# Sixteen adaLN terms moved from a transformer's first attention turn to its output projection, with the FFN gate's broadcasts put together and the last heads' low halves on GpSimd

### What does this kernel compute?

```python
def second_block(x, c, ctx, c_ctx, ...):
    sh1, sc1, g1, sh2, sc2, g2 = adaln(c, w_ada, b_ada)      # split(silu(c) @ w + b, 6)
    csh1, csc1, ... = adaln(c_ctx, w_ada, b_ada)
    h = modulate(rms_norm(x, norm_mix_g), sh1, sc1)          # x * (1 + scale) + shift
    hc = modulate(rms_norm(ctx, norm_mix_g), csh1, csc1)
    y = neighbourhood_attention(h, hc, ...)                  # 16 heads of 128, then @ w_o
    x = x + g1 * y
    hf = modulate(rms_norm(x, norm_ffn_g), sh2, sc2)
    x = x + g2 * conv_ffn(hf, ...)                           # silu(gate) * up, width 5504
```

### What does the change do?

- The adaLN terms are shifted by one sum. Turn 0 has 16 terms instead of 32, in units 7 to 11 (`FIRST_TERMS` instead of `FIRST_TAIL`), and one reduction, at unit 11. Turns 1 to 7 have 32 as before: in slots 0 to 7 the second sum of the turn before, in slots 8 to 11 their own first one. The 16 terms that are left over stand in units 11 to 18 of the output projection, their reduction on TensorE behind unit 16. GpSimd's loads of the weight blocks are shifted in the same way.
- The gate's four broadcasts on TensorE stood behind projection units 11, 13, 15 and 17, all in the bank `X[0]`; now they stand together behind unit 26, in `X[0]` to `X[3]`. The coefficients, `gdiag2` and the copies to `gb2` on VectorE come later accordingly.
- In the projection's first panel the low halves of the heads' outputs are made by GpSimd, behind two weight loads, instead of VectorE (`heads_lo` goes away), and the transposes, their evacuation and the products with the values come one unit later (`lag=1`); the scores keep their places.
- At the FFN's start units 4 and 5 are split between turning steps 4, 5 and 6 instead of after step 7.

```diff
@@ -122,7 +122,7 @@
-FIRST_TAIL = {5: (0,), 6: (1,), 7: (2,), 8: (3, 4, 5), 9: (6, 7, 8), 10: (9, 10), 11: (11,)}
+FIRST_TERMS = {7: range(16, 19), 8: range(19, 23), 9: range(23, 27), 10: range(27, 30), 11: range(30, 32)}
 ROW_NORMS = (0,)
@@ -573,25 +573,32 @@
-            def attention_loads(i):
-                for q in range(8):
+            def attention_loads(i, blocks=range(8)):
+                for q in blocks:
                     s, c = q // 4, q % 4
-                    pool.wait_ge(ada_done, i * 8 + (64 + q - 1))
+                    pool.wait_ge(ada_done, i * 8 + (64 + q - 5))
                     pool.dma_start(ada2[:, q % 2, :, :],
-                                   wa[:, 4 * c:4 * c + 4, bass.ds(i * 768 + (6144 + s * TAIL_W), TAIL_W)])\
+                                   wa[:, 4 * c:4 * c + 4, bass.ds(i * 768 + (6144 + (s - 1) * TAIL_W), TAIL_W)])\
                         .then_inc(ada_in[q % 2], 16)
...
                             .then_inc(eh_ok, 1)
-                    if q == 3:
+                    if q == max(3, blocks[0]) and len(blocks) + blocks[0] == 8:
                         pool.wait_ge(n_t, i * 4 + AHEAD)
...
             pool.wait_ge(e_in, 32 * NH)
-            with pool.Fori(0, 8) as i:
+            attention_loads(0, range(4, 8))
+            with pool.Fori(1, 8) as i:
                 attention_loads(i)
+            attention_loads(8, range(2))
+            for c in range(16):
+                pool.wait_ge(a_hi, OT_AT + c + 1)
+                pool.tensor_tensor(alo[:, c, S:2 * S], oT[:, c, :], ahi[:, c, S:2 * S].bitcast(F32), ALU.subtract)\
+                    .then_inc(a_lo, 1)
+            attention_loads(8, range(2, 4))
@@ -932,14 +939,14 @@
-            def attend_a(i, m):
+            def attend_a(i, m, lag=0):
                 if m < 4:
...
                                    accum_out=nst[:, 8 + m:9 + m]).then_inc(n_p, 1)
-                if 1 <= m <= 4:
-                    T = m - 1
+                if 1 <= m - lag <= 4:
+                    T = m - 1 - lag
                     a = i * 4 + (T - 4)
@@ -991,10 +998,11 @@
             split(U_WO, 3)
-            for m in range(6):
-                attend_a(8, m)
-                heads_hi((2 * m + 2, 2 * m + 3))
-                split(U_WO, 4 + m)
+            for m in range(7):
+                attend_a(8, m, 1)
+                if m < 6:
+                    heads_hi((2 * m + 2, 2 * m + 3))
+                    split(U_WO, 4 + m)
             heads_hi((14, 15))
@@ -1026,7 +1034,10 @@
             split(U_FFN, 3)
-            turn(5, 0, g_ffn, b_ffn, at_=(4, 5, 6, 7))
+            for j in (4, 5):
+                turn(5, 0, g_ffn, b_ffn, at_=(j,))
+                split(U_FFN, j)
+            turn(5, 0, g_ffn, b_ffn, at_=(6, 7))
             act.preload_act_table_set("silu_and_others")
@@ -1070,8 +1081,6 @@
-            for j in range(4, 6):
-                split(U_FFN, j)
             with act.Fori(0, 2) as g:
@@ -1541,7 +1550,7 @@
-            def attend_v(i, m):
+            def attend_v(i, m, lag=0):
@@ -1561,9 +1570,9 @@
                     dve.tensor_scalar(v, v, nst[:, 12 + m:13 + m], None, ALU.mult).then_inc(n_pn, 1)
-                if m in (3, 5):
-                    hh = (m - 3) // 2
-                    dve.wait_ge(n_o, i * 4 + (m - 5 + AHEAD))
+                if m - lag in (3, 5):
+                    hh = (m - lag - 3) // 2
+                    dve.wait_ge(n_o, i * 4 + (m - lag - 5 + AHEAD))
                     dve.tensor_copy(oT[:, bass.ds(i * 2 + (hh - 2), 1), :], X[3][:, 0:S].unsqueeze(1)).then_inc(n_oc, 1)
@@ -1577,23 +1586,25 @@
             def ada_tail(i, slot):
-                ks = ([3 * slot + c for c in range(3)] if slot < 4 else [8 + slot] if slot < 8 else
-                      [16 + 4 * (slot - 8) + c for c in range(4)])
+                ada_terms(i, [3 * slot + c for c in range(3)] if slot < 4 else [8 + slot] if slot < 8 else
+                          [16 + 4 * (slot - 8) + c for c in range(4)])
+
+            def ada_terms(i, ks):
                 for kk in ks:
...
                     if k % 4 == 0:
-                        dve.wait_ge(ada_in[q % 2], i * 64 + (16 * 16 + 16 * (q // 2) + 16))
-                    ins = ada_term(s, k, ada2[:, q % 2, k % 4, :], (acc2, acc3[:, :])[s], 0, k == 0)
+                        dve.wait_ge(ada_in[q % 2], i * 64 + (16 * 16 + 16 * (q // 2) - 16))
+                    ins = ada_term(s, k, ada2[:, q % 2, k % 4, :], (acc3[:, :], acc2)[s], 0, k == 0)
                     if k % 4 == 3:
                         ins.then_inc(ada_done, 1)
-                        dve.wait_ge(ada_done, i * 8 + (64 + q + 1))
+                        dve.wait_ge(ada_done, i * 8 + (64 + q - 3))
                     else:
...
             def ada_out(i, s):
-                dve.wait_ge(ada_mm, i * 2 + (ADA_N + s + 1))
-                dve.tensor_copy(mods[:, bass.ds(i * 6 + (48 + 3 * s), 3)], X[1][:, 4 * s:4 * s + 3]).then_inc(ada_col, 1)
+                dve.wait_ge(ada_mm, i * 2 + (ADA_N + s))
+                dve.tensor_copy(mods[:, bass.ds(i * 6 + (45 + 3 * s), 3)], X[1][:, 4 * s:4 * s + 3]).then_inc(ada_col, 1)
@@ -1606,8 +1617,7 @@
                         spread_early(m)
-                        for slot in FIRST_TAIL.get(m, ()):
-                            ada_tail(i, slot)
+                        ada_terms(i, FIRST_TERMS.get(m, ()))
                     else:
@@ -1615,43 +1625,39 @@
                         norm(i, 2)
-                        ada_out(i, 0)
+                        if not first:
+                            ada_out(i, 0)
...
                 na_turn(i, False)
-            def heads_lo(chunks):
-
-                for c in chunks:
-                    dve.wait_ge(a_hi, OT_AT + c + 1)
-                    dve.tensor_tensor(alo[:, c, S:2 * S], oT[:, c, :], f(ahi[:, c, S:2 * S]), ALU.subtract).then_inc(a_lo, 1)
-
             ada_out(7, 1)
-            heads_lo((0, 1))
             split(U_WO, 3)
-            for m in range(6):
-                attend_v(8, m)
-                heads_lo((2 * m + 2, 2 * m + 3))
-                split(U_WO, 4 + m)
-            heads_lo((14, 15))
+            for m in range(7):
+                attend_v(8, m, 1)
+                if m < 6:
+                    split(U_WO, 4 + m)
...
-                if j == 11:
+                if 11 <= j < 19:
+                    ada_terms(8, range(2 * j - 22, 2 * j - 20))
+                if j == 21:
+                    ada_out(8, 0)
                     dve.wait_ge(ada_col, ADA_N + 16)
...
                                              op0=ALU.add, op1=ALU.mult).then_inc(coef_ok, 1)
-                if 11 <= j < 15:
-                    b = j - 11
+                if 22 <= j < 26:
+                    b = j - 22
                     for c in range(4 * b, 4 * b + 4):
...
                     dve.sem_inc(gb_ok, 1)
-                if j in (15, 17, 19, 21):
-                    b = (j - 15) // 2
+                if 30 <= j < 34:
+                    b = j - 30
                     dve.wait_ge(gb_mm, b + 3)
-                    dve.tensor_copy(gb2[:, 512 * b:512 * b + 512], X[0]).then_inc(gb_rd, 1)
+                    dve.tensor_copy(gb2[:, 512 * b:512 * b + 512], X[b]).then_inc(gb_rd, 1)
@@ -2151,7 +2158,7 @@
-            def attend_p(i, m):
+            def attend_p(i, m, lag=0):
                 if m < 4:
@@ -2159,20 +2166,20 @@
                     if m == 0:
-                        pe.wait_ge(ada_col, i * 2 + ADA_N)
+                        pe.wait_ge(ada_col, i * 2 + (ADA_N - 1))
                     pe.matmul(X[1], qT[:, hh, P * qb:P * qb + P], kT[:, hh, :], start=True, stop=True).then_inc(n_s, 1)
-                if 1 <= m <= 4:
-                    T = m - 1
+                if 1 <= m - lag <= 4:
+                    T = m - 1 - lag
                     a = i * 4 + (T - 4)
...
                     pe.wait_ge(n_pt, a + AHEAD)
-                    if m == 1:
+                    if T == 0:
                         pe.wait_ge(n_rs, i * 6 + AHEAD)
...
                     ins.then_inc(n_tr, 1)
-                if 2 <= m <= 5:
-                    T = m - 2
+                if 2 <= m - lag <= 5:
+                    T = m - 2 - lag
                     hh, qb = T // 2, T % 2
@@ -2250,19 +2257,19 @@
                         norm_sums(i, m - 6)
-                    if m == 9:
-                        if first:
-                            pe.wait_ge(gb_rd, 2)
-                        ada_sums(acc2, X[1], (ada_done, i * 8 + (64 + 4)))
+                    if m == 9 and not first:
+                        ada_sums(acc3, X[1], (ada_done, i * 8 + 64))
                     if m == 10:
...
                     if m == 11:
-                        ada_sums(acc3, X[1][:, 4:8], (ada_done, i * 8 + (64 + 8)))
+                        if first:
+                            pe.wait_ge(gb_rd, 2)
+                        ada_sums(acc2, X[1][:, 4:8], (ada_done, i * 8 + (64 + 4)))
...
                 na_turn(i, False)
```

(18 more changed lines are left out.)

### What did one profiled run look like?

How to read it: one execution, slowest core, us unless ns; L and a number is a source line. 1 busy time by engine, 2 the same in 40 slices (tenths; PEclk the granted TensorE clock), 3 DMA queues, 4 the chain that set the end, 5 groups by cost and what they waited for, 6 DMA issues and landing times.

```text
span 2634.7 us, 40432 instructions
## 1 busy us (share of the span) xinstructions
PE 2546.9 (97%) x14511; PEld 2218.6 (84%) x14511; DVE 1766.3 (67%) x2225; ACT 1178.8 (45%) x1491; POOL 186.4 (7%) x212
## 2 busy tenths in 40 slices
PE   5999989999999999999899999999999999999999
PEld 4988878888888888878788888887788888888887
DVE  4465465778887876687666666666566656665676
ACT  3444444543443544554233333334455534553453
POOL 2100000000000000032111111110100000000000
PEclk8999999999999999999999999999999999999999
DMA  6754447688777877764666656553556566656555
GB/s 163 250 140 114 127 158 233 223 290 277 234 256 247 264 251 241 265 207 142 192 191 196 197 184 188 184 187 126 152 168 189 178 203 180 191 181 202 181 181 172
DMA packets 277833, 520.74 MB, mean 198 GB/s; under 512 B 30680, under 2 KB 100880, under 8 KB 277072
## 3 DMA queue, kind: packets, MB, share of 16 engines
q1 hardware_dynamic: 251616, 403.66, 48.0%
q0 software_dynamic: 25392, 115.14, 14.5%
q10 hardware_dynamic: 704, 0.29, 0.0%
HBM read 511.68 MB, written 10.49 MB: 198 GB/s over the span
## 4 chain that ended last, share of the span: by engine, by line
PE 87%; DVE 5%; DMA 3%; ACT 2%; issue 1%; ACTq 0%; POOL 0%; DVEq 0%; POOLq 0%; SPq 0%
PE ps L1800 30%; PE ps L1819 21%; PE ps L1822 11%; PE ps L2225 6%; PE ps L2237 5%; PE ps L1792 4%; PE ps L2230 3%; DMA raw<-in_w_in 2%; PE ps L2184 1%; DVE wlo L1104 1%; DVE acc L1379 1%; PE ps L2163 1%; ACT whi L645 1%; PE ps L2054 1%; PE ps L2192 1%
## 5 line engine op out<-in xcount | busy, mean ns | idle before, releaser
L1104 DVE TENSOR_TENSOR wlo<-raw,whi 128x1024 fp32r<-128x1024 f32 (+2 forms) x776 | 939.8, 1222 | 494.3 <-ACT whi L645 473.9
L645 ACT ACTIVATE whi<-raw 128x1024 fp32r<-128x1024 f32 (+2 forms) x776 | 801.1, 1040 | 860.5 <-PE ps L1800 382.8
L1800 PE MATMUL ps<-whi,act 128*128 128x512 f32 (+2 forms) x2608 | 797.3, 387 | 9.4 <-DVE wlo L1104 9.1
L1819 PE MATMUL ps<-act,whi 128*128 128x512 f32 x2400 | 660.4, 396 | 6.6 <-DVE wlo L1104 4.1
L1800 PEld LDWEIGHTS ps<-whi,act 128*128 128x128 f32 x2608 | 485.4, 190 | 104.7 <-issue 9.5
L1800 PE MATMUL ps<-wlo,act 128*128 128x512 f32 (+2 forms) x1304 | 501.3, 384 | 0.0
L1819 PEld LDWEIGHTS ps<-act,whi 128*128 128x128 f32 x2400 | 412.0, 190 | 63.0 <-issue 4.8
L1822 PEld LDWEIGHTS ps<-act,wlo 128*128 128x128 f32 x2400 | 370.9, 190 | 52.3 <-issue 0.2
L1822 PE MATMUL ps<-act,wlo 128*128 128x256 f32 x2400 | 384.5, 282 | 0.0
L1800 PEld LDWEIGHTS ps<-wlo,act 128*128 128x128 f32 x1304 | 247.2, 190 | 45.7
L1379 DVE SCALAR_TENSOR_TENSOR arena<-arena,cond 128x768 f32<-128x768 f32 (+1 forms) x330 | 281.4, 875 | 5.9 <-DMA arena<-in_w_ada 2.9
(11 more groups left out here) (307 smaller groups left out, 2146.3 us busy)
## 6 DMA issues: line engine op xcount, KB each, us to landing
arena<-in_w_ada POOLq DMA_DIRECT2D x128, 768.0 KB, 5.6
raw<-in_ffn_w_up SPq DMA_DIRECT2D x160, 512.0 KB, 4.4
raw<-in_w_mlp_in SPq DMA_DIRECT2D x128, 512.0 KB, 4.7
raw<-in_w_mlp_out SPq DMA_DIRECT2D x128, 512.0 KB, 4.9
raw<-in_na_w_qkv SPq DMA_DIRECT2D x96, 512.0 KB, 4.7
raw<-in_ffn_w_down SPq DMA_DIRECT2D x84, 512.0 KB, 4.3
raw<-in_w_in SPq DMA_DIRECT2D x64, 384.0 KB, 3.6
raw<-in_w_in SPq DMA_DIRECT2D x32, 512.0 KB, 4.5
```

The lines of the kernel that those rows point to most:

```text
L645: act.activation(a, b, ACT.Copy).then_inc(hi_done, 1)
L1104: dve.tensor_tensor(a, b, c, ALU.subtract).then_inc(lo_done, 1)
L1800: ins = pe.matmul(o, a, b, start=start and i == 0, stop=last and i == 2, skip_group_check=True)
L1819: pe.matmul(Z[q][:, c, :].rearrange("p (h t) -> p h t", h=2), kn(whi, j)[:, kk, P * c:P * c + P], act2[:, :, k, 0:S], start=k == 0, stop=k ...
```

### How long did it take before?

| | before |
|---|---|
| time, median of 3 (lowest to highest) | 2638.78 us (2638.45 to 2639.59) |
| the profiled execution's own time | 2636.36 us |
| its span in the trace | 2634.7 us |
| TensorE busy | 2546.9 us (97%) |
| VectorE busy | 1766.3 us (67%) |
| ScalarE busy | 1178.8 us (45%) |
| GpSimd busy | 186.4 us (7%) |

### What was predicted before the run?

TensorE, busy 97% of the span, was taken to bound the kernel, so gains come from its idle places. The terms summed to -13.1 us, to 2625.7 us; predicted 2625.5 us, range 2619 to 2633.

### Did it help?

| | before | after |
|---|---|---|
| time, median of 6 (lowest to highest) | 2638.61 us (2633.19 to 2646.47) | 2625.19 us (2619.48 to 2631.83) |
| the profiled execution's own time | 2636.36 us | 2631.83 us |
| its span | 2634.7 us | 2630.2 us |
| VectorE busy | 1766.3 us | 1761.6 us |
| GpSimd busy | 186.4 us | 200.7 us |

A forecast was written before the change was run, and what follows sets the result against it.

The forecast's parts named there:

- the first turn: First attention turn: TensorE's two waits for adaLN sums go, 7.1 us, plus 3.0 for the clock, less 0.3; -9.8 us.
- the FFN's start: At the FFN's start TensorE's 2.8 us wait for a low half goes, units 4 and 5 being split between turning steps; -2.8.
- the projection's first panel: Output projection's first panel: -3.5 us for waits on probabilities, +1.5 for GpSimd's low halves, +1.0 at its start; -1.0.
- the terms' new place: Output projection: 16 adaLN terms, 10.3 us of VectorE, fit beside its other work; +0.5 us for the sum's wait.
- The clock's share: First turn: slower TensorE clock after the two waits costs 2 us behind the longer, 1 us behind the shorter; -3.0.
- the wait of 0.3 us: First turn: the one sum left there gets a short wait like those of the later turns; +0.3 us.
- The reason given for these waits: First turn: all 32 adaLN terms queue with the splits on VectorE, so TensorE waits 4.7 and 2.4 us for sums.
- GpSimd's low halves: Projection's first panel: GpSimd takes 1.4 us for two chunks, +1.5 us for the last heads, +1 at its start behind two loads.
- The rival: Panel units each wait 1.4 us for GpSimd and moved terms delay VectorE's splits: 8 us over the gain, 2647 us; slower 0.04.

### Why the prediction came out right in sum, and where its steps missed

The time was forecast at 2625.5 us and is 2625.19. The terms were less exact: the first turn and the FFN's start gained 2.2 and 1.6 us more than forecast, and the projection's first panel and the terms' new place lost 3.4 and 1.4 us more. That these nearly cancel is luck, and so is a miss of 0.3 us where six runs of the changed kernel spread over 12 us.

- **The first turn, forecast -9.8 us, measured -12.0: this is the main cause.** In the first attention turn TensorE had waited 4.7 and 2.4 us for the two adaLN sums (the reductions of the terms), and its granted clock was 0.50, 1.2 GHz, after the longer wait. Both waits went, and the clock at the turn's end was 1.00; the wait of 0.3 us that was forecast for the sum left there did not come. The clock's share was set too low, at 3 us; by the windows of the kernel before it is about 4.6 us (a clock of 0.94 for 30 us, 0.50 for 4 and 0.80 for 4 more). The turn was also rid of one sum, 0.8 us of TensorE's time. With the adaLN shift and the move of the gate's broadcasts alone the turn took 57.0 us against 69.2, and the kernel 2625.68 us, as fast as the whole change within the interval. Over the four kernels with this first turn it took 55.9 to 58.7 us (in the slowest the clock was 0.57 from 1260 to 1264 us), so the term is known to about 1.5 us.
- **The reason given for these waits, that 32 terms queue with the splits on VectorE, was wrong.** With all 32 terms left in the first turn and six of the eight weight loads taken out, the turn took 57.9 us. The terms waited for transfers through two buffers, which took 5.0 to 6.6 us each on the chain of waits. At the end of that chain GpSimd's mask addition also held one term for 2.2 us; in the run without the six loads eight terms with the same addition beside them took 6.64 us, some 1.5 us more than alone, and TensorE waited only 1.1 us. So, by this run, moving half of the terms away helped because their loads left with them.
- **The projection's first panel, forecast -1.0, measured +2.4.** The step that failed is that TensorE's 3.5 us of waits for the softmax's probabilities go when its transposes come one unit later. They were a symptom: a unit took 5.6 to 5.9 us because ScalarE's exponential, high halves and split and VectorE's split, scores, maximum, scaling and low halves wait for one another in turn. In each such unit of the kernel before, ScalarE waited 2.87 us for VectorE's maximum, and VectorE 0.88 us for the exponential and 0.2 to 0.6 us for the split; with the lag these waits were the same but for one of 0.2 instead of 0.6 us. With the lag alone (low halves on VectorE) the panel took 35.2 us against 34.5, and TensorE's waits got new names. GpSimd's low halves cost another 1.7 us, where 2.5 had been forecast for them: two chunks took it 1.4 to 1.75 us, where VectorE needs 0.75 that lay partly in its wait for ScalarE. That a ring of both engines sets the pace is borne out by leaving ScalarE's 0.71 us of high halves out of that kernel: the panel got 1.2 us shorter, though 2 to 3.5 were expected, since VectorE's leg then became the longer.
- **The FFN's start, forecast -2.8, measured -4.4.** TensorE's wait of 2.8 us for a low half went as forecast. The clock behind it was put at nothing: in the 5 us stretch with that wait it was 0.74, in the next 0.92, and 1.00 in both after the change, about 1.7 us. In all three kernels with the new order of the two splits the FFN took 726.0 to 727.9 us, in the three with the old order 730.9 to 732.3, so the gain is clear and known to about 1.5 us.
- **The 16 terms' new place in the projection, forecast +0.5, measured +1.9.** The sum is itself 0.8 us of TensorE's time, left out here as its saving was in the first turn, and TensorE's wait for it was 1.1 us. VectorE was busy 51.6 of 70 us there, so the terms fit, but two transfers held it for 2.2 us; in the kernel with the shift and the gate's move alone, where one transfer took 9.1 us, TensorE waited 2.1 us and this part took 76.4 us instead of 73.8.
- **The rival, a kernel 8 us slower, in which each of the panel's eight units waits 1.4 us for GpSimd's low halves and the moved terms push VectorE's splits behind TensorE,** had the first wait right in kind and too large: TensorE waited 4.3 us in five waits. It did not wait for VectorE's splits in the projection.

What stays open: how much of the loads' cost is latency behind two buffers and how much is competition with the weight stream. GpSimd's low halves were not tried without the lag, so their 1.7 us is known only beside it. The move of the gate's broadcasts was not tried apart from the shift of the terms; in the changed kernel the sum's 0.8 us and its wait of 1.1 us account for all of the 1.9 us of that part.

### What carries over to other kernels?

An engine's wait for a sum names the engine that wrote it; follow that engine's own waits back before you charge its work, since here a transfer through too few buffers stood behind it. Where two engines hand work to each other in a ring, look there before you move the waiting engine's step: here moving TensorE's transposes only renamed its waits, and the period fell when work left the longer leg. And price a wait of TensorE with what its clock costs behind it: here 7.1 us of waits cost about 4.6 us more.

### What did the runs show of the hardware?

Where a two-input operation of VectorE overlapped an element-wise one of GpSimd, one of them took longer, mostly VectorE's. In each of the turns 1 to 7 of the kernel before, VectorE's split ran into GpSimd's mask addition and took 2.32 us instead of 1.23, for instance (timeline: start, us, what):

```profile
1355.06 1.86 POOL L586 TENSOR_TENSOR arena<-arena,cst 128x768 f32<-128x768 f32 x1
1355.69 2.32 DVE L1104 TENSOR_TENSOR wlo<-raw,whi 128x1024 fp32r<-128x1024 f32 x1 [2.04 <-ACT whi L645]
```

In the first turn it was the adaLN terms, which take 0.62 us each:

```profile
1285.92 4.81 DVE L1379 SCALAR_TENSOR_TENSOR acc<-arena,cond,acc 128x384 f32<-128x384 f32 x4 [0.20 <-DMA arena<-in_w_ada]
```

```profile
1287.14 1.86 POOL L586 TENSOR_TENSOR arena<-arena,cst 128x768 f32<-128x768 f32 x1
```

Four terms took 4.81 us instead of 2.58, all of it lost on one of them. After the change the same happens between GpSimd's low halves and VectorE's splits in the panel, which take up to 1.48 us instead of 1.23:

```profile
1789.20 1.48 DVE L1113 TENSOR_TENSOR wlo<-raw,whi 128x1024 fp32r<-128x1024 f32 x1 [0.87 <-ACT whi L652]
```

```profile
1787.99 1.60 POOL L599 TENSOR_TENSOR act<-arena,act 128x256 fp32r<-128x256 f32 x2 [3.93 <-ACT act L995]
```

It can also be GpSimd's: at the FFN's start after the change a split that began at 1909.35 us took its 1.23 us, and GpSimd's operation that began 0.2 us later took 2.16 us, where the shortest of the eight alike took 1.26 us. The order of the starts does not settle it in these traces, as the term that was held in the first turn began, by GpSimd's rough times, 0.6 us ahead of the addition.

The Trainium skill, "GPSIMD Engine Reference", section Specifications, says that GpSimd shares its SBUF interfaces with VectorE and contends, among others, with VectorE instructions that have two SBUF inputs. By that rule these cases collide, and the trace agrees: 1.1 us on a split behind the mask addition, 2.2 us on a term, 0.25 us on a split behind the low halves.
